# Order of the work at the head of attention: first scores moved up, pooled products moved into six of its steps

**Trace summary.** How to read it: one execution, slowest core, us unless ns; L and a number is a source line. 1 busy time by engine, 2 the same in 40 slices (tenths; PEclk the granted TensorE clock), 3 DMA queues, 4 the chain that set the end, 5 groups by cost and what they waited for, 6 DMA issues and landing times.

```text
span 1317.3 us, 22173 instructions; the slowest of 8 cores (1312.6 to 1317.3 us)
## 1 busy us (share of the span) xinstructions
PE 1211.8 (92%) x7370; PEld 604.6 (46%) x7370; DVE 548.5 (42%) x983; ACT 547.1 (42%) x790; POOL 129.1 (10%) x199
## 2 busy tenths in 40 slices
PE   2669989999999999999998998999999999999995
PEld 1334445654444444444444444655444444444443
DVE  1156857656411121113254784765631111121346
ACT  2464689965511111111165558996651111111112
POOL 2000420000010000000010152000000000000000
PEclk9789999999999999999998998999999999999998
DMA  9934233541265443223322423353214232323215
GB/s 178 228 85 89 57 65 66 85 77 23 43 99 94 80 76 53 49 44 57 60 43 55 97 50 65 66 98 65 38 27 82 47 65 35 62 44 60 45 29 192
DMA packets 32841, 94.60 MB, mean 72 GB/s; under 512 B 5472, under 2 KB 8928, under 8 KB 31968
## 3 DMA queue, kind: packets, MB, share of 16 engines
q0 software_dynamic: 24336, 75.41, 34.6%
q1 hardware_dynamic: 8400, 17.78, 3.8%
HBM read 158.09 MB, written 10.49 MB: 128 GB/s over the span
## 4 chain that ended last, share of the span: by engine, by line
PE 77%; ACT 7%; DMA 6%; DVE 5%; issue 4%; DVEq 0%; ACTq 0%; SPq 0%; POOL 0%; POOLq 0%
PE PS L808 28%; PE PS L835 10%; PE PS L791 6%; PE PS L768 6%; PE PS L526 5%; PE PS L638 5%; ACT ARENA L1034 4%; PE PS L845 4%; DMA RING<-w_in 3%; PE PS L622 3%; PE PS L542 2%; DMA RING<-w_ada 2%; PE PS L858 2%; PE PS L876 1%; DMA EDGE<-c_edge 1%
## 5 line engine op out<-in xcount | busy, mean ns | idle before, releaser
L808 PE MATMUL PS<-HY,RING 128*128 128x512 bf16 x1728 | 374.6, 379 | 1.2 <-DVE ARENA L1457 1.2
L808 PEld LDWEIGHTS PS<-HY,RING 128*128 128x128 bf16 x1728 | 168.7, 98 | 204.3 <-issue 2.5
L1457 DVE TENSOR_TENSOR ARENA<-PS,XB 128x512 bf16<-128x512 f32 x132 | 84.5, 685 | 329.2 <-PE PS L808 271.5
L1044 ACT ACTIVATE XB<-PS 128x512 bf16<-128x512 f32 x132 | 70.8, 598 | 356.3 <-PE PS L808 315.8
L1034 ACT ACTIVATE ARENA<-PS,NBA 128x1024 bf16<-128x1024 f32 x176 | 186.5, 1115 | 15.7 <-PE PS L623 15.1
L912 ACT ACTIVATE SQ<-X 128x512 bf16<-128x512 f32 (+1 forms) x116 | 70.2, 620 | 222.8 <-DVE X L1450 174.1
L526 PE MATMUL PS<-HY,RING 128*128 128x512 bf16 x576 | 134.3, 382 | 5.6 <-ACT ARENA L1108 2.1
L1450 DVE SCALAR_TENSOR_TENSOR X<-PS,MOD,X 128x512 f32<-128x512 f32 x90 | 67.5, 750 | 169.9 <-PE PS L845 128.3
L835 PE MATMUL PS<-ARENA,RING 128*128 128x512 bf16 x576 | 126.3, 379 | 1.9 <-DVE ARENA L1457 1.4
L638 PE MATMUL PS<-ARENA 128*128 128x129 bf16 x1408 | 110.1, 224 | 0.3 <-ACT ARENA L1034 0.3
L638 PEld LDWEIGHTS PS<-ARENA 128*128 128x128 bf16 x1408 | 82.3, 99 | 36.2 <-issue 33.8
(11 more groups left out here) (163 smaller groups left out, 1184.3 us busy)
## 6 DMA issues: line engine op xcount, KB each, us to landing
RING<-w_ffn_in POOLq DMA_DIRECT2D x44, 512.0 KB, 6.1
RING<-w_ada POOLq DMA_DIRECT2D x36, 512.0 KB, 7.2
RING<-w_in POOLq DMA_DIRECT2D x18, 512.0 KB, 7.0
RING<-w_ffn_out POOLq DMA_DIRECT2D x16, 512.0 KB, 5.7
X<-xin SPq DMA_DIRECT2D x6, 1024.0 KB, 12.4
RING<-w_out POOLq DMA_DIRECT2D x8, 512.0 KB, 7.7
yout<-X SPq DMA_DIRECT2D x4, 1024.0 KB, 4.5
ARENA<-w_ada POOLq DMA_DIRECT2D x6, 512.0 KB, 26.3
```

The lines of the kernel that those rows point to most:

```text
L808: ins = e.matmul(PS[:, base + t, :], slot[:, k, jj * 128:jj * 128 + 128], HY[:, k, tile(t)], start=(k == 0), stop=(k == 7))
L1044: e.activation(out=XB[:, b, :], in_=PS[:, psum.bank(key), :], func=AF.Silu).then_inc(*psum.empty(key))
L1457: e.tensor_tensor(out=ACTB[:, j, tile(t)], in0=PS[:, psum.bank(key), :], in1=XB[:, len(ffn_done) % 3, :], op=ALU.mult).then_inc(*psum.empt ...
```

**Old kernel.**

| | before |
|---|---|
| median of 3 runs, us | 1318.68 |
| lowest and highest, us | 1318.3, 1319.69 |
| time of the profiled execution, us | 1318.83 |
| its span on the slowest core (core 7), us | 1317.3 |
| spans of the 8 cores, us | 1312.6 to 1317.3 |
| TensorE matmul busy | 1211.8 us, 92% |
| ScalarE busy | 547.1 us, 42% |
| VectorE busy | 548.5 us, 42% |
| share of TensorE in the chain that ended last | 77% |

**Computes.**

```python
pooled = multiscale_pool(p_pool).reshape(B, L, N_POOL_GROUPS, POOL_GROUP)
y_a = jnp.einsum('blgc,gcd->blgd', pooled, w_pool[l]).reshape(B, L, POOL_WIDTH) * pool_scale[l]
...
q1, q2, k1, k2 = (apply_axial_rope(t, *rope) for t in (q1, q2, k1, k2))
...
s1 = jnp.einsum('bqhd,bkhd->bhqk', a1, k1) * scale
s2 = jnp.einsum('bqhd,bkhd->bhqk', a2, k2) * scale
p = jax.nn.softmax(s1, axis=-1) - lam * jax.nn.softmax(s2, axis=-1)
return jnp.einsum('bhqk,bkhe->bqhe', p.astype(v.dtype), v)
...
y = jnp.concatenate([y_a, y_b, y_c], axis=-1) @ w_out[l]
x = x + g1 * y
```

**Modification.** TensorE issues `scores(l, 0)` right behind the last q/k group and ahead of the last rotation's matmul; `scores(l, 1)` follows that, and then the last column sums. The counter of PSUM banks is set anew as the last piece of q/k begins (`i == 2`), so its six groups take banks 4, 0, 1, 2, 4 and 0. The six pooled matmuls run in steps 0, 1, 2, 4, 7 and 8 in bank 7, and VectorE evicts them in place of ScalarE. The conditioning pair of step 60 moves to step 61, and its transposition from 62 to 63.

```diff
--- before.py
+++ after.py
@@ -305,8 +305,9 @@
 
 
     ADA1_AT = {6: 0, 14: 2, 22: 4, 30: 6}
-    ADA_MM = dict(zip((3, 15, 27, 39, 51, 60, 70, 80), range(8, 24, 2)))
-    ADA_TURN = dict(zip((5, 17, 29, 41, 53, 62, 72, 82), range(8, 24, 2)))
+    ADA_MM = dict(zip((3, 15, 27, 39, 51, 61, 70, 80), range(8, 24, 2)))
+    ADA_TURN = dict(zip((5, 17, 29, 41, 53, 63, 72, 82), range(8, 24, 2)))
+    POOLED_AT = dict(zip((0, 1, 2, 4, 7, 8), [(j, t) for j in range(2) for t in range(NT)]))
     slot_of = {key: i % RING_SLOTS for i, (key, _, _) in enumerate(pieces)}
 
     piece_end = {}
@@ -643,6 +644,13 @@
             if kc < last:
                 ins.then_inc(*pe_pv.up((l, g)))
 
+        def pooled_mm(l, j, t):
+            key = ("pm", l, j, t)
+            for w in psum.take(key, 7):
+                e.wait_ge(*w)
+            e.wait_ge(*dve_pool.at((l, j)))
+            e.matmul(PS[:, 7, :], WPBD[:, l * 2 + j, :], POOLED[:, j, tile(t)], start=True, stop=True).then_inc(*psum.fill(key))
+
         def turn(l, U):
 
             i = U["i"]
@@ -690,6 +698,8 @@
             waiting, sums = [], []
             for i in QK_ORDER:
                 n = 0
+                if i == 2:
+                    state["fb"] = 3
                 batch = (i - 1) % 2
                 if i in (3, 4):
                     sums.append((l, batch, 0))
@@ -714,32 +724,23 @@
                 if i == 1:
                     while sums:
                         bound_sums(*sums.pop(0))
-            while waiting:
-                rope(waiting.pop())
-
-            for j in range(2):
-                for t in range(NT):
-                    e.wait_ge(*dve_pool.at((l, j)))
-                    bk = next_bank()
-                    key = ("pm", l, j, t)
-                    for w in psum.take(key, bk):
-                        e.wait_ge(*w)
-                    e.matmul(PS[:, bk, :], WPBD[:, l * 2 + j, :], POOLED[:, j, tile(t)], start=True, stop=True
-                             ).then_inc(*psum.fill(key))
-            while sums:
-                bound_sums(*sums.pop(0))
-
             for cc in range(2):
                 e.wait_ge(*cv_in[cc].at(l))
             e.wait_ge(*const_ck.at(l))
             e.wait_ge(*v_ones.at(l))
             scores(l, 0)
+            while waiting:
+                rope(waiting.pop())
             scores(l, 1)
+            while sums:
+                bound_sums(*sums.pop(0))
             for g in range(len(STEPS)):
                 if g + 2 < len(STEPS):
                     scores(l, g + 2)
                 for n in PV_AT[g]:
                     pv(l, n)
+                if g in POOLED_AT:
+                    pooled_mm(l, *POOLED_AT[g])
                 if g == 6:
                     bound_turn(l, 1, 7)
                 if g == 12:
@@ -1115,12 +1116,7 @@
                         ev_qk(l, i, half, t)
                 if i == 4:
                     bound_root(l, 0)
-            for j in range(2):
-                for t in range(NT):
-                    key = ("pm", l, j, t)
-                    e.wait_ge(*psum.full(key))
-                    e.activation(out=POOLED[:, j, tile(t)], in_=PS[:, psum.bank(key), :], func=AF.Copy,
-                                 scale=SVT[:, 56 + 2 * l + j:57 + 2 * l + j]).then_inc(*psum.empty(key))
+            e.wait_ge(*dve_pool.at((l, 1)))
             for g in range(len(STEPS)):
                 exp(l, g)
                 if g == 9:
@@ -1456,6 +1452,12 @@
             e.wait_ge(*psum.emptied(("gatef", l, j, t)))
             e.tensor_tensor(out=ACTB[:, j, tile(t)], in0=PS[:, psum.bank(key), :], in1=XB[:, len(ffn_done) % 3, :], op=ALU.mult).then_inc(*psum.empty(key))
             ffn_done.append(key)
+
+        def ev_pooled(l, j, t):
+            key = ("pm", l, j, t)
+            e.wait_ge(*psum.full(key))
+            e.tensor_scalar(out=POOLED[:, j, tile(t)], in0=PS[:, 7, :], scalar1=SVT[:, 56 + 2 * l + j:57 + 2 * l + j],
+                            scalar2=None, op0=ALU.mult).then_inc(*psum.empty(key))
 
         def lam_sums():
             e.wait_ge(*const_lam.at("lamv"))
@@ -1551,6 +1553,7 @@
                 todo += [(U["out"], unit_out, (l, U)), (U["square"], unit_square, (l, U))]
                 if U["i"] < 11:
                     todo += [(U["scale"], unit_scale, (l, U)), (U["y"], unit_y, (l, U))]
+            todo += [(g + 0.1, ev_pooled, (l, j, t)) for g, (j, t) in POOLED_AT.items()]
             todo += [(g + 0.2, ada_rows, (l, j)) for g, j in ADA_MM.items()]
             todo += [(g + 0.4, ada, (l, j)) for g, j in ADA_TURN.items()]
             for at, part, args in sorted(todo, key=lambda x: x[0]):
```

**Forecast.** ScalarE was taken as the limit at the head of attention and, at the full clock, afterwards (busy 11.69 of 12 us). The terms: 1318.7 - 6.8 - 1.5 + 1.2 - 1.0 = 1310.6 us; predicted 1311 us, between 1307.5 and 1315.

**Effect.** About level: a run takes 0.19% less time than it did.

The changed kernel took 1316.53 us (median of 20 runs) against 1319.04 us for the kernel before: a ratio of 0.9981, 95% interval 0.9973 to 0.9988. It is 2.5 us faster, where 7.7 us were forecast. Some executions of every kernel, with one die disturbed, took up to 1522 us; the ratios here and the medians and ratios of the experiments leave those out.

What follows compares the result with a forecast made beforehand.

Steps and rivals of the forecast that it cites:

- The first exp earlier: Head of attention: first exp starts 3.1 us earlier in layer 0 and 3.7 in layer 1, 6.8 us together.
- The bank counter: Last q/k groups: no term of its own; only the first scores' wait for bank 0, until 178.04 and 799.78 us.
- strongest way to the other side: Head of attention: earlier pause for bank 0 lowers the clock longer, eating the gain; near 1320 us; same 0.12, slower 0.04.
- The pooled products inside the steps: First attention steps: six pooled matmuls need 1.3 to 1.5 us per layer, mostly hidden in TensorE's slack; 1.2 us charged in all.
- The clock: Behind TensorE's pause at attention's head: a shorter pause returns about half the low-clock losses, 1.5 us over both layers.
- The conditioning pair a step later: Conditioning pair in attention: a step later most of its 1.5 us wait for VectorE is covered; 0.5 us per layer, 1 us.

**Why the prediction was wrong.**

The main cause of the small gain is two costs that the change brought with it. One was missed and one was priced at a quarter of its size. A restart of the counter of PSUM banks made TensorE stand 2.99 us in layer 0 and cost 3.5 us with the low clock behind it; the six pooled products inside the first attention steps cost 5.2 us, where 1.2 us were forecast. Together they took back 8.7 us of a gain of 11.0 us.

**The first exp earlier, forecast 6.8 us: 6.4 us.** The forecast said that the first scores would wait only until VectorE empties bank 0, instead of the six pooled evictions. From the last q/k group's start to the first exp it takes 4.24 us instead of 7.12 in layer 0 (core 7), and 797.56 - 793.32 = 4.24 us instead of 803.99 - 796.28 = 7.71 in layer 1: 2.9 and 3.5 us. The scores did wait for bank 0, 1.6 us, as forecast; the first exp then came 0.74 us behind the end of VectorE's product and not 0.5 to 0.6 us.

**The bank counter, at nothing in the sum: the first step that failed.** The change sets the counter anew ahead of the last six q/k groups. The prediction read the new bank order only at its end, for when the scores can start, and not at its beginning. In layer 0 the group before the reset already holds bank 4, and the first group after it is given bank 4 too. TensorE stood 2.99 us until VectorE had emptied it, and part of the work that followed ran at the half clock. With the reset taken out of layer 0 alone the kernel took 3.5 us less; with the reset alone put into the kernel before it took 4.5 us more. The Trainium skill, page "Perfetto Trace Analysis", section "Optimizing Tensor Performance", says that independent groups of matmuls should rotate through the PSUM banks so that one's eviction overlaps the next one's matmuls. The trace agrees: where two groups in succession had one bank, TensorE stood 2.99 us, and with two banks there the group started 0.1 us behind the work before it. The prediction's strongest way to the other side did name the clock and bank 0, but put the pause behind the last group, where it is 1.57 us long, not in front of these six groups.

**The pooled products inside the steps, forecast 1.2 us: 5.2 us, the second step that failed, and with 4.0 us the larger miss.** With the reset out of layer 0, leaving the products out as well took the kernel from 1314.90 to 1309.67 us. The forecast took TensorE's idle 2 of 12 us as room for them. But the room has to lie in the steps where the products stand: there a step has 0.18 us of it, a product needs 0.30 us (1.8 us for six, where 1.3 to 1.5 us were reckoned), and a product right behind another waits until VectorE has emptied bank 7, the one bank that all six use. The first ten exps of layer 1 took 12.73 us with the products and 10.63 us without, and ScalarE lost another 0.5 us behind them; layer 0 lost about as much.

**The clock, forecast 1.5 us back: 2.8 us with pause and products gone, but in layer 0 of the changed kernel the restart of the counter undid it.** The forecast was that a shorter pause of TensorE costs less of the low clock behind it. The first ten exps took 11.54 us (layer 0) and 12.50 us (layer 1) in the kernel before, core 7, and 10.63 us each once pause and products were both gone: 0.9 and 1.9 us. Over the eight cores the gain was 0.9 and 1.7 us in the mean, as in layer 0 three cores still had a low clock. By stretch, 798 to 814 us, the granted clock was 0.79 on seven cores before and 0.89 on the eighth; in the changed kernel it was 1.00 on seven and 0.89 on one. Busy time by stretch on core 0, before and after: TensorE, its weight loads, VectorE, ScalarE, GpSimd, then granted clock, DMA share, GB/s.

```profile
798.00:814.00 16.00, 12.30 (x110) 7.09 (x111) 2.89 (x9) 13.41 (x17) 4.09 (x6) 0.79 0.26 40
```

```profile
798.00:814.00 16.00, 13.18 (x135) 7.32 (x132) 8.15 (x19) 12.35 (x14) 6.53 (x7) 1.00 0.29 50
```

In layer 0 the pause in front of the last six q/k groups spoiled it: on the chip of the experiments seven of eight cores had 0.89 from 180 to 196 us with the reset, and one of eight without it. The first ten exps took 13.74 to 13.78 us on those seven cores and 12.66 us on the one at the full clock, 1.1 us less.

**The conditioning pair a step later, forecast 1 us: 1.8 us.** TensorE's wait fell from 1.5 to 0.6 us in each layer, and the twelve exps around it (from the 59th to the 71st) took 0.9 us less in either layer. No run tested it by itself.

The sum with the sizes found: 6.4 us from the earlier exps, 2.8 from the clock, 1.8 from the pair give 11.0, where the kernel with neither the reset in layer 0 nor the products was 1320.69 - 1309.67 = 11.0 us faster than the kernel before. Less 3.5 for the reset and 5.2 for the products leaves 2.3 us, the difference measured on that chip. That the first sum meets so closely is partly luck: its terms are read on core 7, and the clock's would be 2.6 us over all cores.

**What to carry to other kernels.**

When a change restarts a rotation of buffers, look at the buffer that is held at the moment of the restart, in every layer: the counter that is right at the end of a stretch can be wrong at its start, and in one layer only. Slack of an engine is spent step by step: compare the time of one step on either engine (here 0.88 against 1.06 us), not busy shares over a longer stretch. Work that moves into a tight loop with one buffer of its own needs turns at least as far apart as the work and its eviction take together: here 1.49 us from the start of one product to the next (801.51 to 803.00 us), in steps of 0.88 us.

**What the runs showed of the hardware that was not expected.**

The same pause of 2.99 us was followed at once by a low clock on some cores and not on others: in the profiled execution on the first chip four of eight showed under 1.00 between 160 and 176 us (core 0, 0.89; core 1, 0.79; core 7, 1.00), all eight having stood equally long. The Trainium skill, page "TensorE: Matmul & The Clock Gate", section "What's actually happening", says that the gate's activity window runs freely and that the point at which the clock changes depends on where in it the first matmul falls. The traces are in keeping with it: cores with the same pause got different clocks. The four cores spared at first were not spared for long: from 180 to 196 us cores 2, 3 and 6 had 0.89 and core 7 had 0.79. Rows of cores 1 and 7 of the changed kernel, columns as above:

```profile
160.00:176.00 16.00, 13.01 (x69) 5.80 (x68) 10.39 (x19) 8.31 (x14) 6.95 (x5) 0.79 0.21 38
...
160.00:176.00 16.00, 13.01 (x84) 6.47 (x82) 12.26 (x21) 10.14 (x17) 6.30 (x5) 1.00 0.28 59
```

TensorE is busy 13.01 us on both, but in that time it did 69 matmuls on the one and 84 on the other: a busy share does not show a low clock.
